# Splitting rows before they are normed in the choice of experts, a gather in two halves, and two weight units outside the ring

## The diff under test

Rows are split as they are, and no longer normed first. The split of columns 0 to 511 (half 0) moves into the output projection; half 1 follows later. The norm's factor becomes a row of its own, split by GpSimd, gathered by seven more matmuls (`slot_scales`), and multiplied in when VectorE evacuates the gather, all eight tiles of it. The gather is done in two halves: half 0 ahead of a pair, half 1 behind the second unit of the pair's first expert. The first three combine matmuls move behind the first matrix. The sum of squares is folded before its matmul, and its root is one instruction. The bias of the first matrix is rounded on ScalarE. The output projection's units lie in other slots and one pair of expert units waits for an earlier one of them. Units 6 and 7 of the first expert are loaded, in four transfers, to buffers outside the ring, and the ring holds units 16 and 17 in their place. Three matmuls without a use (`keep_busy`) stand behind the counts. Cut to its core, with renamed semaphores left out:

```diff
-LATE_SLOT = [14, 15, 11, 12, 13, 4, 5, 8] + [2, 0, 1, 9, 10, 3, 6, 7] + [14, 15, 4, 5]
+LATE_SLOT = [14, 15, 11, 12, 13, 4, 5, 8] + [2, 0, 1, 9, 10, 3, 6, 7] + [4, 15, 0, 5]
...
+        hx = [m(at, 3 * HALF).bitcast(BF16).rearrange("p (s t d) -> p s t d", s=3, t=2) for at in (8448, 0)]
+        hx_c = [m(at + 3 * HALF, HALF // 2).bitcast(BF16) for at in (8448, 0)]
+        hx_hi = [[hx[half][:, 0, 0, :], hx[half][:, 0, 1, :], hx_c[half]] for half in range(2)]
+        htmp = [[m(at, HALF) for at in (first, 12544, 13056)] for first in (10752, 7712)]
...
+        early = [m(1792, 1536), m(7200, 512), outp[0], cells(xT_at + 1024, xT_at + 2048)]
...
-                              (U_VC + 6, U_XQ + 2), (U_VC + 5, U_XQ + 3), (U_VC + 7, U_XQ + 3), (U_XO, U_KC),
-                              (U_XO + 1, U_KC + 1), (U_XO + 2, U_KC + 5), (U_XO + 3, U_KC + 6)):
+                              (U_VC + 6, U_XQ + 2), (U_VC + 5, U_XQ + 3), (U_VC + 7, U_XQ + 3), (U_XO + 1, U_KC + 1),
+                              (U_XO, U_KC + 5), (U_XO + 3, U_KC + 6)):
...
+                    if first and j < SLOTS + W1_UNITS:
+                        sp.wait_ge(units_used, j - SLOTS)
+                    else:
+                        sp.wait_ge(units_used, g * (BODY * EXP_UNITS) + j + 1 - SLOTS + 1)
                     load_expert_units(sp, i * BODY, j)
...
+            wait_unit_used(sp, U_KC + 4)
+            load_expert_units(sp, 0, 6 - EARLY, at=6)
+            wait_unit_used(sp, U_VC + 1)
+            load_unit(U_XO + 2)
+            for u, j in ((U_VC + 3, 2), (U_VC + 4, 4), (U_VC + 7, 0), (U_XO, 12), (U_XO + 1, 8),
+                         (U_XO + 2, 10), (U_XO + 3, 14)):
                 wait_unit_used(sp, u)
-                load_expert_units(sp, 0, j)
-            turn(0, 0, first=SLOTS)
+                if j < W1_UNITS:
+                    load_expert_units(sp, 0, j - EARLY if j else SLOTS, at=j)
+                else:
+                    load_expert_units(sp, 0, j)
+            rows_r = w1[0, (W1_UNITS - EARLY) * P:W1_UNITS * P, :].rearrange("(p r) c -> p r c", r=EARLY)
+            sp.wait_ge(proj, 64)
+            sp.dma_start(early[1], rows_r[:, 0, 1536:2048]).then_inc(early_in, 16)
...
+            pool.wait_ge(yrs_done, 1)
+            link(pool.tensor_copy(r_part[:, 0, :], yrs))
+            link(pool.tensor_tensor(r_rest, yrs, r_part[:, 0, :], ALU.subtract))
+            link(pool.tensor_copy(r_part[:, 1, :], r_rest))
+            link(pool.tensor_tensor(r_part[:, 2, :], r_rest, r_part[:, 1, :], ALU.subtract))
+            link(pool.tensor_copy(r_rows, r_part[:, :, 0:2].unsqueeze(3).to_broadcast([P, 3, 2, P])))
+            for part in range(COPIES):
+                q = slice(TS * part, TS * part + TS)
+                pool.tensor_copy(r_rows_c[q], r_part[q, part, 2:3].to_broadcast([TS, P])).then_inc(r_rows_done, 1)
...
+            def upper_rows(n):
+                half, tt = n // TT, n % TT
+                R = ROWS_C[tt]
+                if half == 0:
+                    act_e.wait_ge(y_ev, n + 1)
+                    src = y[0:R, tt, 0:HALF]
+                else:
+                    act_e.wait_ge(y_ps, n + 1)
+                    src = ps[Y_BANK[n]][0:R, :]
+                a.copy(hx_hi[half][tt][0:R, :], src).then_inc(h_hi, 1)
...
+                elif k == 4:
+                    act_e.wait_ge(b1_split, 4)
+                    upper_rows(0)
+                    upper_rows(1)
+                elif k == 5:
+                    middle_rows(0)
+                    middle_rows(1)
+                    upper_rows(2)
+                elif k == 6:
+                    middle_rows(2)
...
+            a.activation(yrs, ps[L_BANK[0]][:, NE:NE + TT], ACT.Sqrt, bias=eps, scale=1.0 / D).then_inc(std_done, 1)
...
+            def slot_scales(nth):
+
+                act_e.wait_ge(rs_ps, nth)
+                a.copy(r_slot, ps[5][:, 0:P]).then_inc(rs_done, 1)
...
+                a.copy(y[0:R, tt, HALF:D], ps[Y_BANK[TT + tt]][0:R, :]).then_inc(y_ev, 1)
+                if tt == 1:
+                    slot_scales(1)
+            for n in range(TT, 2 * TT):
+                middle_rows(n)
...
             for c in range(KT):
                 residual(c, 56, KT)
-                if c == 2:
+                if c < 2:
+                    bias_rest(c)
+                elif c == 2:
                     lower_part(15)
-                if c < 6:
-                    split_bias(c)
-                if c == 5:
+                elif c == 3:
+                    bias_rest(2)
+                elif c == 4:
                     x_rows(range(2))
-                if c == 6:
+                elif c == 5:
+                    rest_part(0)
+                    rest_part(1)
                     x_rows(range(2, TT))
-
-
-            dve.wait_ge(y_std, TT)
+                    third_part(0)
+                    third_part(1)
...
+                    rest_part(2)
+                    third_part(2)
+
+            dve.wait_ge(rsq_done, KT)
+            dve.wait_ge(rsq_sum, KT - 2)
+            copies = sq_c.rearrange("p (a t) -> p a t", t=TS)
+            first, last_sq = (sq_r[:, k, SEQ:T].unsqueeze(1).to_broadcast([P, P // TS, TS]) for k in (0, KT - 1))
+            v.tensor_tensor(copies, first, last_sq, ALU.add).then_inc(rsq_sum, 1)
+            v.tensor_tensor(sq_r[:, 0, 0:SEQ], sq_r[:, 0, 0:SEQ], sq_r[:, KT - 1, 0:SEQ], ALU.add).then_inc(rsq_sum, 1)
...
+            def evac_gather(nth, parity, half):
+
+                dve.wait_ge(xg_ps, 2 * nth - 1 + half)
+                if half == 0:
+                    dve.wait_ge(rs_done, nth)
+                for k in range(4 * half, 4 * half + 4):
+                    last = v.scalar_tensor_tensor(xg[parity][:, k, :], ps[4 + half][:, (k % 4) * P:(k % 4 + 1) * P],
+                                                  gain_k[:, k:k + 1], r_slot, ALU.mult, ALU.mult)
+                last.then_inc(xg_done_hi if half else xg_done_lo, 1)
...
-            dve.wait_ge(gain_in, 16)
-            evac_gather(1, 0)
+            dve.wait_ge(wr_in, 48)
+            evac_gather(1, 0, 0)
+            for n in range(TT, 2 * TT):
+                rest_part(n)
+            for n in range(TT, 2 * TT):
+                third_part(n)
+            link(v.tensor_scalar(place[:, :, NE:NE + 2], place[:, :, 0:2], -float(CAP), None, ALU.add))
...
-                        dve.wait_ge(xg_ps, g * BODY + j + 2)
+                        evac_gather(pair + 1, (j // 2) % 2, 1)
                         select_pair(e + 2)
-                        add_combined(pair + r, range(TT))
...
                     if j % 2 == 0:
-                        evac_gather(g * (BODY // 2) + j // 2 + 2, (j // 2 + 1) % 2)
+                        evac_gather(pair + 2, (j // 2 + 1) % 2, 0)
+                        add_combined(pair + r, range(TT))
...
+                if c == 4:
+                    pe.wait_ge(x_add, KT + 4)
+                    x_rows(range(2))
                 if c == 5:
-                    x_rows(range(2))
-                if c == 6:
                     x_rows(range(2, TT))
...
-            pe.wait_ge(rsq_done, KT + 2)
-            pe.wait_ge(rsq_sum, KT - 2)
+            pe.wait_ge(rsq_sum, KT)
             for tt in range(TT):
-                for k in (0, KT - 1):
-                    q = sq_r[:, k, tt * P:(tt + 1) * P] if tt < 2 else sq_c[:, min(k, 1), :]
-                    last = t.matmul(ps[L_BANK[tt]][0:ROWS_C[tt], NE:NE + 1], q, ones[:, 0:1],
-                                    start=(k == 0), stop=(k == KT - 1))
+                q = sq_r[:, 0, tt * P:(tt + 1) * P] if tt < 2 else sq_c
+                last = t.matmul(ps[L_BANK[0]][:, NE + tt:NE + tt + 1], q, ones[:, 0:1], start=True, stop=True)
             last.then_inc(rss_ps, 1)
+
+            def keep_busy(n):
+
+                for _ in range(n):
+                    t.matmul(ps[4][:, 0:P], ones, ident, start=True, stop=True)
...
+            keep_busy(3)
+
+            def gather(half):
+
+                for d in range(4):
+                    out = ps[4 + half][:, d * P:(d + 1) * P]
                     cols_d = slice(256 * (d // 2) + d % 2, 256 * (d // 2) + 256, 2)
                     for tt in range(2):
-                        for s in range(3):
-                            t.matmul(out, hx[:, s, tt, cols_d], sel[:, tt, :], start=(tt == 0 and s == 0), stop=False)
-                    last = t.matmul(out, hx_c[0:COPIES * TS, cols_d], sel[0:COPIES * TS, 2, :], start=False, stop=True)
-                    if d % 4 == 3:
-                        last.then_inc(xg_ps, 1)
+                        for part in range(3):
+                            t.matmul(out, hx[half][:, part, tt, cols_d], sel[:, tt, :], start=(tt == 0 and part == 0), stop=False)
+                    last = t.matmul(out, hx_c[half][0:COPIES * TS, cols_d], sel[0:COPIES * TS, 2, :], start=False, stop=True)
+                    if half == 0 and d == 1:
+                        slot_scales()
```

(169 more changed lines are left out.)

138 lines of the change are left out of this document (59 added, 79 removed).

## The program it belongs to

```python
def moe_ffn(h, w_router, b_router, w1, b1, w2, b2):      # h = rms_norm(x, norm_ffn_g), fp32
    t = h.reshape(-1, D)                                   # T = 288, D = 1024
    logits = (t @ w_router + b_router).astype(jnp.float32)
    top_v, top_e = lax.top_k(logits, TOP_K)                # TOP_K = 4
    gates = jax.nn.softmax(top_v, axis=-1)
    ...
    def expert_block(args):                                # once for each expert
        xb, e = args
        hh = xb @ w1[e] + b1[e]                            # w1[e]: 1024 x 2048
        glu, lin = jnp.split(hh, 2, axis=-1)
        glu = jnp.minimum(glu, SWIGLU_LIMIT)
        lin = jnp.clip(lin, -SWIGLU_LIMIT, SWIGLU_LIMIT)
        act = glu * jax.nn.sigmoid(SWIGLU_ALPHA * glu) * (lin + 1.0)
        return act @ w2[e] + b2[e]                         # w2[e]: 1024 x 1024
    ...
    # y[token] = sum over its experts of gate * row; then x = x + y, and rms_norm(x, norm_final_g)
```

## Where the time went without the edit

| | |
|---|---|
| time of the profiled execution | 1229.21 us |
| its span | 1227.5 us |
| TensorE busy | 1149.0 us (94%) |
| VectorE busy | 414.1 us (34%) |
| ScalarE busy | 249.1 us (20%) |
| DMA | 466.54 MB, mean 380 GB/s |
| chain that ended last | PE 57%, DMA 33%, DVE 6%, ACT 2%, issue 2% |
| largest links of that chain | DMA ring<-w 30%, PE L1812 21%, PE L1847 12% |

### Its profile

One profiled execution on the slowest core, in us unless ns is written; L12 is line 12 of the kernel. 1 busy time (PEld: TensorE's weight loads), 2 busy tenths in 40 slices (PEclk: granted clock), 3 DMA queues, 4 the chain that ended last, 5 costly groups with the idle time before them and its releaser, 6 DMA issues.

```text
span 1227.5 us, 16636 instructions
## 1 busy us (share of the span) xinstructions
PE 1149.0 (94%) x6735; PEld 584.2 (48%) x6735; DVE 414.1 (34%) x744; ACT 249.1 (20%) x414; POOL 64.6 (5%) x99
## 2 busy tenths in 40 slices
PE   8999999997999999999898989898989898989996
PEld 7998899795434434343333323232323232323332
DVE  6798766485122221212121312212121212121214
ACT  4753343424101111110111111010111110111012
POOL 5302001131000000000000000000000000000000
PEclk9999999998999999999999999999999999999999
DMA  9465599996999999999999999999999999999994
GB/s 317 151 206 183 172 361 344 366 323 221 402 427 428 429 428 428 429 428 429 429 429 428 428 428 429 429 428 428 429 429 429 428 428 428 428 429 429 429 428 163
DMA packets 79749, 466.54 MB, mean 380 GB/s; under 512 B 4384, under 2 KB 51008, under 8 KB 54912
## 3 DMA queue, kind: packets, MB, share of 16 engines
q1 hardware_dynamic: 72816, 455.36, 90.6%
q0 software_dynamic: 1504, 6.13, 1.6%
q10 hardware_dynamic: 5392, 4.54, 1.2%
HBM read 460.32 MB, written 5.70 MB: 380 GB/s over the span
## 4 chain that ended last, share of the span: by engine, by line
PE 57%; DMA 33%; DVE 6%; ACT 2%; issue 2%; SPq 0%; POOL 0%; ACTq 0%; DVEq 0%
DMA ring<-w 30%; PE bank L1812 21%; PE bank L1847 12%; PE bank L1461 6%; PE bank L1787 5%; PE bank L1767 4%; PE bank L1421 2%; PE bank L1599 2%; DMA ring<-w_in 2%; DMA rest<-b 1%; DVE split L910 1%; PE bank L1831 1%; ACT rest L831 1%; ACT split L594 1%; PE bank L1768 1%
## 5 line engine op out<-in xcount | busy, mean ns | idle before, releaser
L1812 PE MATMUL bank<-ring,rest 128*64 128x512 f32 x2048 | 458.0, 595 | 38.2 <-DMA ring<-w 24.0
L1812 PEld LDWEIGHTS bank<-ring,rest 128*64 128x64 f32 x2048 | 143.6, 136 | 332.4 <-issue 267.5
L1847 PE MATMUL bank<-ring,rest 128*64 128x512 f32 x1024 | 226.8, 595 | 17.0 <-ACT rest L831 17.0
L1346 DVE TENSOR_SCALAR rest<-bank 128x512 f32<-128x512 f32 x32 | 22.1, 692 | 487.2 <-PE bank L1812 487.2
L1461 PE MATMUL bank<-split 128*128 128x288 f32 x896 | 144.9, 297 | 0.2 <-DVE split L1128 0.2
L1325 DVE TENSOR_TENSOR rest<-rest,bank 128x512 f32<-128x512 f32 (+1 forms) x102 | 66.9, 680 | 228.1 <-PE bank L1787 228.0
L1847 PEld LDWEIGHTS bank<-ring,rest 128*64 128x64 f32 x1024 | 71.3, 137 | 151.1 <-issue 134.8
L1461 PEld LDWEIGHTS bank<-split 128*128 128x128 f32 x896 | 128.6, 188 | 1.5 <-issue 0.6
L827 ACT ACTIVATE rest<-rest 128x512 f32<-128x512 f32 x32 | 20.2, 630 | 523.7 <-DVE rest L1346 523.7
L1787 PE MATMUL bank<-rest 128*128 128x512 f32 (+1 forms) x204 | 98.4, 611 | 1.3 <-ACT rest L839 1.3
L839 ACT COPY rest<-bank 64x512 f32<-64x512 f32 x64 | 37.1, 579 | 225.3 <-PE bank L1847 224.5
(11 more groups left out here) (297 smaller groups left out, 754.5 us busy)
## 6 DMA issues: line engine op xcount, KB each, us to landing
ring<-w SPq DMA_DIRECT2D x192, 2048.0 KB, 33.5
ring<-w_in SPq DMA_DIRECT2D x12, 1024.0 KB, 7.8
ring<-k_t SPq DMA_DIRECT2D x8, 1024.0 KB, 12.6
ring<-v_c SPq DMA_DIRECT2D x8, 1024.0 KB, 7.5
ring<-w_xk SPq DMA_DIRECT2D x4, 1024.0 KB, 5.2
ring<-w_xv SPq DMA_DIRECT2D x4, 1024.0 KB, 6.8
ring<-w_out SPq DMA_DIRECT2D x4, 1024.0 KB, 7.2
ring<-w_xq SPq DMA_DIRECT2D x4, 1024.0 KB, 12.6
```

What stands on the lines that cost most here:

```text
L1812: last = t.matmul(out, slots[:, k, :], w[:, col], start=False, stop=(k == KT - 1))
L1847: last = t.matmul(ps[2][CAP * ds:CAP * ds + CAP, :], actT[:, at:at + CAP], w[:, b, 512 * ds:512 * ds + 512], start=(a == 0 and b == 0), st ...
```

## A guess before measuring

From about 600 us the weight stream bounds the kernel (58.7 us a pair, TensorE 54.2). First expert matmul 7 to 8.5 us sooner, 1.5 back, net 5.5 to 7: 1224.9 us, range 1221.5 to 1228.5.

## On the chip

About level: a run takes 0.44% less time than it did.

The changed kernel takes 1224.72 us (median of 4 runs, 1223.65 to 1226.24), the one before 1231.41 us beside it. The ratio is 0.9956, 95% interval 0.9944 to 0.9968: 3.9 to 6.9 us less. The profiled execution took 1224.67 us, its span is 1222.9 us (before 1229.21 and 1227.5). TensorE is busy for 1153.7 us, VectorE for 428.5, ScalarE for 240.6.

A forecast was written before the change was run, and what follows sets the result against it.

The forecast's parts named there:

- Only the queue's last standstill counts: Weight queue: the end moves only with its dip at 320 to 325 us, where units 24 and 25 wait for TensorE.
- The two units outside the ring bring nothing by themselves: Weight queue before the last standstill: its loads can be done in time anyway, so the two units alone gain nothing.
- From the choice to the first expert matmul, 5 to 6 us remain: Positions and selection about 1.7 us, half a gather with scales about 2, evacuation about 1.3; 12.4 us before.
- The shorter sum of squares with its single root: One square root in place of three and two folded sums: about 1 us more gained before the first expert matmul.
- The first matmul comes 7 to 8.5 us sooner: First expert matmul, 297.28 us before: sooner by the shorter path from the choice plus about 1 us from root and sums.
- 1.5 us back: First expert matmul to second matrix: half gather 1.6, scales 0.4, wait about 1 go in; 1.6 us of gather go out.
- a wait of about 1 us for the split of the second half of the columns: Between first expert matmul and second matrix: TensorE waits about 1 us for the second half's split.
- The forecast of 5.5 to 7 us: Net gain up to the second matrix: first matmul 7 to 8.5 us sooner, 1.5 us given back.
- The loop's slack takes the new work: Loop over expert pairs: additional scales, 0.4 us a pair, fit in TensorE's 4.5 us of slack.
- the way to a slower kernel: VectorE's gather evacuation delays TensorE over 4.5 us a pair; at 5.5, about 1241 us; chance of slower 0.04.

## Review

### Why the time was forecast rightly, and two of its steps wrongly

The forecast was 1224.9 us, and the kernel took 1224.72 (before 1231.41, ratio 0.9956, 0.9944 to 0.9968). The main cause of the gain is that TensorE reaches the first expert sooner, because the split of the rows' first half of columns no longer stands between the choice of experts and the first gather. From the first matmul that reads the choice to the first expert matmul 12.12 us passed before and 5.06 after. With that split alone put back behind the choice it was 10.62 us, and the kernel took 1230.95 us, ratio 1.0012 to the kernel before (1.0002 to 1.0022). Part of what the split cost was the clock: in the kernel before TensorE stood still for 5.05 us and then gathered the first half of the columns at a granted clock of 0.50, in 3.15 us, where the second half took 1.75 at full clock.

**Only the queue's last standstill counts: right.** The forecast said that the end hangs on the moment when TensorE has used the second unit of the first expert's second matrix, since that frees the slots for units 24 and 25 and the weight queue never stands still again. In eight kernels whose spans lie between 1220.6 and 1236.3 us, the load of these units is issued 3.7 us behind the start of that matrix, and the time from the start of the matrix to the end is 908.5 to 909.3 us. Twenty useless matmuls (4.7 us) ahead of it took the whole gain (ratio 1.0001, 0.9986 to 1.0017); as many behind it (5.0 us) left 0.55 us (ratio 0.9965, 0.9953 to 0.9977), because TensorE is ahead of the queue by 4.2 us for each pair of experts (54.55 against 58.74).

**The two units outside the ring bring nothing by themselves: right.** Without them the span is 1223.0 us against 1222.9, the time 1225.08 us (ratio 0.9965, 0.9943 to 0.9986). They move a standstill of 5 us from ahead of the first expert (4 GB/s from 290 to 295 us without them) to behind its first matrix (59 GB/s from 315 to 320 us with them). The interval is too wide to exclude 1 us or 2, but it does exclude the 4.9 us that 2 MB take at 428 GB/s, which would have brought the time near that of the kernel before.

**From the choice to the first expert matmul, 5 to 6 us remain: right.** It is 5.38 us (287.29 to 292.67), where it was 12.44 before. The shorter sum of squares with its single root was to give about 1 us and gave 0.95, from the end of the router's matmuls to the positions (4.39 before, 3.44 after).

**"The first matmul comes 7 to 8.5 us sooner": wrong, it came 4.61 us sooner.** The term that the sum left out is the output projection, which starts 4.00 us later. So that one pair of expert units can be loaded sooner, the change puts the projection's third unit into a slot that comes free later, behind a 2 MB expert load. The unit's load is issued at 234.00 us instead of 225.07 and lands 9.4 us after, and ScalarE's cast of it starts at 243.48 instead of 239.24. TensorE waits 2.50 us and then runs at a granted clock of 0.52 (246 to 248 us). 0.60 us of the 4.00 come back within the projection. The kernel before with these slots and loads alone is slower by 0.37% (0.23 to 0.51), 4.5 us. With them taken out of the changed kernel, the projection began 3.56 us sooner, 0.8 us went to a new wait for GpSimd, and the span fell by 2.3 to 1220.6 us; its time, 1222.37 us, is not told apart from the changed kernel's by the ratios (0.9945 against 0.9956).

The late issue is what makes the unit late, and not a slower load: from issue to landing it took 10.8 us in the kernel before and 9.4 in the changed one. The loads ahead of it on the queue land first: the 2 MB of expert weights, issued at 226.54 us, landed at 240.4, and the unit at 243.4. The Trainium skill, "DMA: Bandwidth & Descriptors", section "Queues, rings and completion order", says that each DMA engine takes the descriptors of a ring in their order; the trace agrees, as these two loads landed in the order of their issue.

**"1.5 us back" behind the first matmul: wrong, 0.27 us came back.** From the first matmul to the second matrix it was 21.38 us before and 21.65 after. The forecast counted a wait of about 1 us for the split of the second half of the columns. There is none: VectorE ends it as TensorE ends the second unit, at about 296.2 us. The added work that is left is the scales' seven matmuls, 0.4 us by forecast and by the timeline.

**The sum.** By the profiles: +4.00 where the projection begins, -1.55 to the positions, -7.06 to the first expert matmul, +0.27 to the second matrix, -0.26 behind it: -4.60 us. The forecast of 5.5 to 7 us took one loss of 3.4 us (4.00 less the 0.60 that came back) as nothing and another too large by 1.2 us. With both put right it is 3.3 to 4.8 us, which holds the 4.60. The medians differ by 6.7 us, with an interval of 3.9 to 6.9, so that the forecast time was met to 0.2 us partly by luck: the steps that the profiles show account for about 4.6 us.

**The loop's slack takes the new work: right.** A pair costs TensorE 54.55 us, 0.31 more than before (0.4 were forecast), still under 58.74. VectorE, which now evacuates the whole gather, holds nothing up: between 320 and 575 us the only wait of TensorE on another engine that the profile lists is that for ScalarE's copy ahead of a second matrix, 4.4 us in nine waits, as before (4.6). So the way to a slower kernel, a loop held up by VectorE, did not open.

Not tried: the norm's factor by itself, the three matmuls behind the counts, and the bias on ScalarE. How much of the 12.12 us the gather in halves gives apart from the split is read from one kernel only (10.62 with the split put back, so about 1.5 us), not isolated.

### What to carry to other kernels

Where a transfer stream sets the end, find the last moment at which it stands still and what it waits for there: only what comes before that moment on the waited-for engine moves the end, and bytes loaded earlier than that only move the idle time. When loads are reordered to get some of them out sooner, follow the one that was put behind: its own reader may be the critical path of another stage, as here, where the price was about 4 us at that stage against a gain of about 7 behind it. Check that the steps add up in the trace even when the total fits.

### What the runs showed of the hardware

TensorE's granted clock fell after short waits. Behind the 2.50 us wait of the changed kernel it was 0.52 between 246 and 248 us, nearly all of that time at the lower of its two levels (1.2 of 2.4 GHz), and it was 1.00 again from 250 us on. With the split put back behind the choice TensorE stood for 3.70 us, and the 35 matmuls of the gather and the scales took 3.68 us up to the next matmul, where the changed kernel, with no wait there, took 1.98 us. So a wait of 3.70 us cost 5.4. The Trainium skill, "TensorE: Matmul & The Clock Gate", section "Part 1: The HAM clock gate", puts it so: "the default state is throttled, and activity releases the throttle"; the trace agrees, with 0.50 granted from 294 to 300 us, behind the wait, and 0.98 from 300 to 302 us, after TensorE had been at work again.

A 1 MB load on this queue took 9.4 to 13.2 us from issue to landing in six profiled executions with the same order of loads, and its reader started between 243.23 and 248.29 us. The same amount takes 2.45 us at the 428 GB/s of the busy queue (an estimate from the profile's mean rate).
